# GLU of a state-space branch computed between the attention's pairs instead of between the merge's blocks

**Profile.** One profiled execution on the slowest core, in us unless ns is written; L12 is line 12 of the kernel. 1 busy time (PEld: TensorE's weight loads), 2 busy tenths in 40 slices (PEclk: granted clock), 3 DMA queues, 4 the chain that ended last, 5 costly groups with the idle time before them and its releaser, 6 DMA issues.

```text
span 2002.2 us, 27360 instructions; the slowest of 8 cores (1972.6 to 2002.2 us)
## 1 busy us (share of the span) xinstructions
PE 1871.7 (93%) x9451; PEld 901.9 (45%) x9612; DVE 1135.2 (57%) x1498; ACT 627.7 (31%) x997; POOL 223.0 (11%) x215
## 2 busy tenths in 40 slices
PE   4999999985576999999999999999999999999998
PEld 1455666642232444444444444444444444444443
DVE  5777898744454677777776624334251525343344
ACT  2334676664352243333333312112030302111120
POOL 4443555410000000000010100000000000000000
PEclk8888999997797999999999999999999999999999
DMA  9924444485674643345449981202020111212011
GB/s 150 144 85 96 129 127 111 135 147 155 200 164 86 147 130 95 100 111 126 119 130 197 155 176 43 64 21 85 0 97 9 64 43 45 61 35 71 22 64 43
DMA packets 156631, 199.33 MB, mean 100 GB/s; under 512 B 56000, under 2 KB 128576, under 8 KB 153040
## 3 DMA queue, kind: packets, MB, share of 16 engines
q1 hardware_dynamic: 82816, 134.91, 20.7%
q0 software_dynamic: 62544, 49.03, 18.5%
q10 hardware_dynamic: 11136, 13.64, 2.0%
HBM read 167.79 MB, written 70.39 MB: 119 GB/s over the span
## 4 chain that ended last, share of the span: by engine, by line
PE 83%; DMA 9%; DVE 3%; issue 2%; ACT 1%; SPq 1%; POOL 0%; DVEq 0%; ACTq 0%; POOLq 0%
PE ps L1375 22%; PE ps L1385 22%; PE ps L1184 10%; PE ps L269 7%; PE ps L1207 5%; PE ps L262 3%; PE ps L252 3%; PE ps L1162 3%; PE ps L1192 3%; DMA bias<-bias_t 2%; DMA h_scratch<-xh 2%; DMA xT<-xT 2%; PE ps L1195 1%; PE ps L867 1%; DMA rec_scratch<-dcp 1%
## 5 line engine op out<-in xcount | busy, mean ns | idle before, releaser
L1375 PE MATMUL ps<-hT,wup 128*128 128x512 bf16 x2008 | 441.2, 379 | 3.4 <-DVE xh L1320 1.3
L1385 PE MATMUL ps<-wdn,a 128*128 128x512 bf16 x2007 | 441.2, 379 | 2.2
L1375 PEld LDWEIGHTS ps<-hT,wup 128*128 128x128 bf16 x2048 | 200.3, 98 | 243.1 <-issue 1.7
L1385 PEld LDWEIGHTS ps<-wdn,a 128*128 128x128 bf16 x2048 | 200.4, 98 | 241.6
L1396 DVE SCALAR_TENSOR_TENSOR a<-ps,sq 128x512 bf16<-128x512 f32 x256 | 173.8, 689 | 179.3 <-ACT sq L1418 178.7
L1418 ACT ACTIVATE sq<-ps 128x512 f32<-128x512 f32 x256 | 152.7, 597 | 283.7 <-PE ps L1375 275.4
L1404 DVE SCALAR_TENSOR_TENSOR xh<-xh,ps 128x512 f32<-128x512 f32 x64 | 44.0, 688 | 340.0 <-PE ps L1385 318.8
L1184 PE MATMUL ps<-xTb,wgt 128*128 128x512 bf16 x1007 | 230.4, 379 | 0.9
L269 PE MATMUL ps<-xT,wqk 128*128 128x512 bf16 x738 | 184.5, 395 | 1.9
L1184 PEld LDWEIGHTS ps<-xTb,wgt 128*128 128x128 bf16 x1024 | 100.3, 98 | 120.7
L1426 ACT ACTIVATE rstd<-mv 128x1 f32<-128x1 f32 x32 | 6.5, 203 | 452.7 <-DVE mv L1258 452.7
(11 more groups left out here) (169 smaller groups left out, 2002.8 us busy)
## 6 DMA issues: line engine op xcount, KB each, us to landing
xh<-x SPq DMA_DIRECT2D x32, 512.0 KB, 4.5
h_scratch<-xh SPq DMA_DIRECT2D x32, 512.0 KB, 2.9
xh<-h_scratch SPq DMA_DIRECT2D x32, 512.0 KB, 3.5
out<-xh SPq DMA_DIRECT2D x32, 512.0 KB, 2.6
v_scratch<-VSt ACTq DMA_DIRECT2D x24, 384.0 KB, 2.7
VV<-v_scratch SPq DMA_DIRECT2D x6, 1536.0 KB, 12.8
xTb<-xT POOLq DMA_DIRECT2D x8, 1024.0 KB, 11.3
wup<-w_up POOLq DMA_DIRECT2D x8, 1024.0 KB, 28.7
```

What stands on the lines that cost most here:

```text
L1375: m = e.matmul(bank[k % 8], wup[k // 4][:, kc, (k % 4) * 128:(k % 4 + 1) * 128], hT[b % 2][:, kc, :], start=kc == 0, stop=kc == 7)
L1385: m = e.matmul(bank[i], a1[:, kc, t * 128:(t + 1) * 128], wdn[oh * 4 + kc // 8][:, kc % 8, :], start=kc == 0, stop=kc == 31)
```

**Starting point.**

| | before |
|---|---|
| time, median of 3 (lowest to highest) | 1988.54 us (1987.89 to 1989.39) |
| profiled execution: span of its slowest core (all cores) | 2002.2 us (1972.6 to 2002.2) |
| PE busy in the span | 1871.7 us (93%) |
| DVE, ACT busy in the span | 1135.2 us (57%), 627.7 us (31%) |
| 430 to 640 us: PE, DVE, ACT busy; granted TensorE clock | 133.95, 102.27, 92.32 us; 0.80 |
| 640 to 1070 us (merge): PE, DVE, ACT busy; granted clock | 426.54, 327.79, 142.59 us; 1.00 |
| 1070 to 2002 us (MLP): PE, DVE, ACT busy; granted clock | 915.51, 383.44, 173.25 us; 1.00 |

**Reference program.**

```python
# h: (L, D) per core; q, k, v, u (ssm input), g (gates) are slices of h @ w_in
# B: dilated causal window attention, 3 groups x 4 heads of 64, mixed by softmax denominators
y_attn = (wts[..., None] * jnp.stack(outs)).sum(0).reshape(bsz, seqlen, 256)
# A: state space, GELU, GLU
y_ssm = jax.nn.gelu(s5_ssm(u, ...))                       # (L, 512)
glu_a, glu_b = jnp.split(y_ssm @ w_glu, 2, axis=-1)       # w_glu: (512, 1024)
y_ssm = glu_a * jax.nn.sigmoid(glu_b)
# merge, norm, MLP, norm
gate_ssm, gate_attn = jnp.split(jax.nn.sigmoid(g + b_gate), 2, axis=-1)
mix = (gate_ssm * (y_ssm @ w_ssm_proj) + gate_attn * (y_attn @ w_attn_proj)) @ w_out
h = layer_norm(ALPHA * h + mix, ln1_g, ln1_b)
ff = jnp.square(jax.nn.relu(h @ w_up)) @ w_down
h = layer_norm(ALPHA * h + ff, ln2_g, ln2_b)
```

**Modification.** The GLU products move from the merge into the attention. Two products stand for each of 32 gates; the 64 products are spread over pairs 12 to 91, between the scores of the next pair and the sums of the pair before, which are now taken one pair later. `PT` has four buffers instead of three. sigmoid(x) is written as (1 + tanh(x/2))/2: ScalarE takes tanh, VectorE multiplies (tanh + 1) with the other half, the factor 0.5 goes into the merge's last add. The result is stored to DRAM by ScalarE's queue and loaded back a block at a time. The GLU's input `YT` is loaded before the second pair of passes instead of after the first half. Reciprocals and normalisations come 4 and 10 pairs after their piece instead of 2 and 5, and those of the last three pieces partly in the first merge block. Weight loads are reordered on Pool's queue: the gate weights come after the biases of passes 2 to 4 and ahead of that of pass 5. In the merge the output projection's first two products start before the last merged column group is there. Many buffers get new addresses.

```diff
-    PT = [sb(f"PT{i}", (158 + i * 2) * KB, [2, 512], BF16) for i in range(3)]
+    PT = [sb(f"PT{i}", (158 + i * 2) * KB, [2, 512], BF16) for i in range(4)]
+    GLU0, GLU1 = 12, 92
...
+    def glu_parts(G):
+        n = GLU1 - GLU0
+        return range(64 * (G - GLU0) // n, 64 * (G + 1 - GLU0) // n) if GLU0 <= G < GLU1 else ()
+
+    def glu_product(e, x):
+        q, half = x // 2, 1 - x % 2
+        b, m_ = q // 4, q % 4
+        if x == 0:
+            e.wait_ge(d_wg, 16)
+            e.wait_ge(d_YT, 64)
+        if q:
+            e.wait_ge(s_ag if half else s_gl, q)
+        YTv = YT.rearrange("p k (t c) -> p k t c", t=8)
+        for kc in range(4):
+            c0 = half * 512 + m_ * 128
+            m = e.matmul(bank[6 + half], wg[:, kc, c0:c0 + 128], YTv[:, kc, :, b * 64:(b + 1) * 64], start=kc == 0, stop=kc == 3)
+        m.then_inc(s_pg, 1)
+
+    def glu_gate(e, q):
+        e.wait_ge(s_pg, 2 * q + 1)
+        if q:
+            e.wait_ge(s_gl, q)
+            store_glu(e, q - 1)
+        e.activation(sgs.rearrange("p (c t) -> p c t", t=8), bank[7].rearrange("p (t c) -> p c t", t=8),
+                     AF.Tanh, scale=0.5).then_inc(s_ag, 1)
+
+    def store_glu(e, q):
+        e.dma_start(out=y2_d[q // 4, :, q % 4, :], in_=y2st[q % 4]).then_inc(d_y2[q % 4], 16)
+
+    def glu_mult(e, q):
+        e.wait_ge(s_ag, q + 1)
+        if q >= 4:
+            e.wait_ge(d_y2[q % 4], 16 * (q // 4))
+        e.wait_ge(s_pg, 2 * q + 2)
+        e.scalar_tensor_tensor(y2st[q % 4].rearrange("p (c t) -> p c t", t=8), sgs.rearrange("p (c t) -> p c t", t=8), 1.0,
+                               bank[6].rearrange("p (t c) -> p c t", t=8), ALU.add, ALU.mult).then_inc(s_gl, 1)
 
     def pe_att(e):
         e.wait_ge(s_prV, 1)
         score_part(e, 0, 0)
+        for G in range(97):
+            if G < 95:
+                score_part(e, (G + 1) // 16, (G + 1) % 16)
+            for x in glu_parts(G):
+                glu_product(e, x)
+            if G:
+                pv_part(e, (G - 1) // 16, (G - 1) % 16)
...
+    def act_att(e):
+        exp_part(e, 0)
         for G in range(96):
             if G < 95:
-                score_part(e, (G + 1) // 16, (G + 1) % 16)
-            pv_part(e, G // 16, G % 16)
...
+                exp_part(e, G + 1)
+            for x in glu_parts(G):
+                if x % 2 == 0:
+                    glu_gate(e, x // 2)
...
     def dve_att(e):
-        for G in range(96):
+        for G in range(97):
             for n in range(8):
-                if G == acc_of_piece(n) + 2:
+                if G == acc_of_piece(n) + 4 and n < 6:
                     recip_piece(e, n)
-                if G == acc_of_piece(n) + 5:
+                if G == acc_of_piece(n) + 10 and n < 5:
                     norm_piece(e, n)
-            acc_part(e, G // 16, G % 16)
+            for x in glu_parts(G):
+                if x % 2:
+                    glu_mult(e, x // 2)
+            if G:
+                acc_part(e, (G - 1) // 16, (G - 1) % 16)
 
     def pool_att(e):
         e.wait_ge(s_py, 32)
-        e.wait_ge(d_vst[0], 192)
-        e.wait_ge(d_vst[1], 192)
         e.dma_start(out=wg, in_=kcp(w_glu_d)).then_inc(d_wg, 16)
-        e.dma_start(out=wsp, in_=kcp(wsp_d)).then_inc(d_wsp, 16)
-        gate_piece(e, 0)
-        gate_piece(e, 1)
         e.wait_ge(d_yg[0], 256)
         e.wait_ge(d_yg[1], 256)
-        load_xT(e, 0)
         e.dma_start(out=wap, in_=kcp(wap_d)).then_inc(d_wap, 16)
-        for rho in range(2, 6):
+        for rho in range(2, 5):
             e.wait_ge(s_sc, 16 * (rho - 1))
             load_bias(e, rho)
+        e.wait_ge(s_nrm, 8)
+        for q in range(4):
+            gate_piece(e, q)
+        e.wait_ge(s_sc, 64)
+        load_bias(e, 5)
         e.wait_ge(s_sc, 80)
-        gate_piece(e, 3)
-        load_up(e, 0)
+        load_xT(e, 0)
+        e.dma_start(out=wsp, in_=kcp(wsp_d)).then_inc(d_wsp, 16)
         e.wait_ge(s_pv, 80)
-        load_xT(e, 1)
+        e.dma_start(out=wout[0], in_=kcp(wout_d[:, 0:512])).then_inc(d_wout[0], 16)
...
     def pe_mix(e):
-        glu(0)
         for b in range(NB):
...
-            if b + 1 < NB:
-                glu(b + 1)
...
+            e.wait_ge(s_dm, 24 * b + 21)
+            out_part(0, 0, 7)
+            out_part(1, 0, 7)
             e.wait_ge(s_dm, 24 * (b + 1))
+            out_part(0, 7, 8)
+            out_part(1, 7, 8)
+            for o in range(2, 8):
+                out_part(o, 0, 8)
...
     def dve_mix(e):
-        glu(0)
...
-                e.tensor_tensor(mrg[:, m_, :], gs, ga, ALU.add).then_inc(s_dm, 1)
+                e.scalar_tensor_tensor(mrg[:, m_, :], gs, 0.5, ga, ALU.mult, ALU.add).then_inc(s_dm, 1)
...
                 if b == 0 and m_ == 0:
+                    norm_piece(e, 5)
+                    recip_piece(e, 6)
+                if b == 0 and m_ == 2:
                     norm_piece(e, 6)
-                if b == 0 and m_ == 1:
                     recip_piece(e, 7)
                 if b == 0 and m_ == 4:
                     norm_piece(e, 7)
-            if b + 1 < NB:
-                glu(b + 1)
```

More of the change, by code:

```diff
@@ L137, in build_program @@
     y_d = nc.dram_tensor("y_scratch", [8, 128, 2, 512], BF16, kind="Internal").ap()
+    y2_d = nc.dram_tensor("glu_scratch", [8, 128, 4, 512], BF16, kind="Internal").ap()
     h_d = nc.dram_tensor("h_scratch", [L, D], F32, kind="Internal").ap()
@@ L839, in build_program @@
     yst = [sb(f"yst{i}", (199 + i * 2) * KB, [1024], BF16) for i in range(2)]
-    YT = sb("YT", 6 * KB, [4, 4096], BF16)
+    YT = sb("YT", 70 * KB, [4, 4096], BF16)
+    wg = sb("wg", 166 * KB, [4, 1024], BF16)
+    sgs = sb("sgs", 197 * KB, [512])
+    y2st = [sb(f"y2st{i}", (203 + i) * KB, [512], BF16) for i in range(4)]
+    GLU0, GLU1 = 12, 92
+    d_wg, d_y2 = sem("d_wg"), sems("d_y2", 4)
+    s_pg, s_ag, s_gl = sem("glu_matmul"), sem("glu_tanh"), sem("glu_done")
     d_bias, d_qkr, d_vr, d_YT = sems("d_bias", 2), sems("d_qkr", 2), sems("d_vr", 2), sem("d_YT")
@@ L890, in pv_part @@
                 if t % nblk:
-                    prev = PT[G % 3][:, h, 128:256] if j else PT[(G - 1) % 3][:, h, 384:512]
+                    prev = PT[G % 4][:, h, 128:256] if j else PT[(G - 1) % 4][:, h, 384:512]
                     e.matmul(bk[:, h, j, :], vv[:, t - 1, h * 64:h * 64 + 128], prev, start=True, stop=False)
-                m = e.matmul(bk[:, h, j, :], vv[:, t, h * 64:h * 64 + 128], PT[G % 3][:, h, j * 256:j * 256 + 128],
+                m = e.matmul(bk[:, h, j, :], vv[:, t, h * 64:h * 64 + 128], PT[G % 4][:, h, j * 256:j * 256 + 128],
                              start=t % nblk == 0, stop=True)
         m.then_inc(s_pv, 1)
+    def glu_parts(G):
[30 more added lines that the diff above has]
+                               bank[6].rearrange("p (t c) -> p c t", t=8), ALU.add, ALU.mult).then_inc(s_gl, 1)
     def pe_att(e):
@@ L899, in pe_att, with exp_part @@
         score_part(e, 0, 0)
+        for G in range(97):
[5 more added lines that the diff above has]
+                pv_part(e, (G - 1) // 16, (G - 1) % 16)
+    def exp_part(e, G):
+        e.wait_ge(s_sc, G + 1)
+        if G >= 4:
+            e.wait_ge(s_pv, G - 2)
+        e.activation(PT[G % 4].rearrange("p h c -> p (h c)"), ps[:, G % 2 * 1024:G % 2 * 1024 + 1024], AF.Exp).then_inc(s_ex, 1)
+    def act_att(e):
+        exp_part(e, 0)
         for G in range(96):
             if G < 95:
-                score_part(e, (G + 1) // 16, (G + 1) % 16)
-            pv_part(e, G // 16, G % 16)
-    def act_att(e):
-        for G in range(96):
[L907 to L910, removed]
+                exp_part(e, G + 1)
+            for x in glu_parts(G):
+                if x % 2 == 0:
+                    glu_gate(e, x // 2)
+        e.wait_ge(s_gl, 32)
+        store_glu(e, 31)
     def acc_part(e, rho, s):
@@ L1022, in sp_att @@
         load_v(1)
+        e.wait_ge(s_py, 32)
+        e.wait_ge(s_un, NU)
+        for i in range(2):
+            e.wait_ge(d_vst[i], 192)
+            e.wait_ge(d_yg[i], 256)
+        for kc in range(4):
+            e.dma_start(out=YT[:, kc, :], in_=yd_d[kc * 128:(kc + 1) * 128, :]).then_inc(d_YT, 16)
         for rho in (2, 3):
@@ L1035, in sp_att @@
                 y_out(e, 3)
-                e.wait_ge(d_yg[0], 256)
-                e.wait_ge(d_yg[1], 256)
-                e.dma_start(out=YT, in_=kcp(yd_d)).then_inc(d_YT, 16)
                 load_qk(5)
@@ L1043, in sp_att @@
                 load_y(e, 1)
+                load_glu(e, 0)
+            if n == 6:
+                e.wait_ge(s_pv, 96)
+                load_glu(e, 1)
         y_out(e, 7)
@@ L1050, in build_program @@
     xh = [sb(f"xh{i}", (46 + i * 4) * KB, [D]) for i in range(4)]
-    wg = sb("wg", 70 * KB, [4, 1024], BF16)
-    wsp = sb("wsp", 78 * KB, [4, 1024], BF16)
+    wsp = sb("wsp", 102 * KB, [4, 1024], BF16)
     wap = sb("wap", 190 * KB, [2, 1024], BF16)
     hbf = [sb(f"hbf{i}", (166 + i * 2) * KB, [D], BF16) for i in range(2)]
```

(82 more changed lines are left out.)

**Predicted.** Attention was taken as bound by pairs and small-DMA waits, the merge by TensorE. Savings of 13 (attention), 10 (first GLU) and 48 us (merge), with a few for evictions, made about 75 us: 1913 us, range 1888 to 1943 us.

**Outcome.** Run time went down by 0.53%.

The changed kernel takes 1980.18 us (median of 20 executions, 1972.51 to 2289.46 us) against 1989.24 us for the kernel before (20 executions, 1986.68 to 2007.10 us): ratio 0.9947, 95% interval 0.9925 to 0.9968. So the change is worth about 10 us, not 75.

A forecast was written before the change was run, and what follows sets the result against it.

The forecast's parts named there:

- forecast 48 us shorter: Merge: the GLU products of seven blocks, 6.91 us each, leave TensorE's path, 48 us less.
- TensorE alone set the pace there: Merge, 640 to 1070 us: TensorE is busy 427 of 430 us, so work removed from it shortens the stage.
- forecast some 25 us shorter: Attention with first GLU: attention ends some 13 us earlier, and 10 us of first GLU behind it go.
- The pace of the attention's pairs: Attention: GLU products in 80 pairs add 0.69 us each, so a pair goes from 1.33 to about 2.0 us.
- The term for waits: Attention: 20 us left for waits, as most earlier waiting would lie under the products or beside sums taken later.
- two other waits: Within the 20 us: GLU input a few us late at its first pair; first merge block needing later normalised pieces.
- the way to the slower side: Attention, ScalarE: exp and tanh alternate tables, two loads per gate, 82 us, ending near 2005 us; chance of slower 0.04.

**Why the prediction was wrong.**

The main cause: in both stages the change puts short transfers that TensorE's path needs behind or beside loads of 1 MB and more that cast to bf16, and these hold them up. Forecast were 75 us less; measured were 1980.2 us against 1989.2 us, ratio 0.9947 (0.9925 to 0.9968). With these loads started later or behind the short ones, and the merge's gate weights cut to an eighth, the kernel took 1942.5 us. The runs named here read the MLP's input by a plain load instead of a transposing one; the changed kernel with that alone took 1985.5 us.

**The merge, forecast 48 us shorter, became 23.5 us shorter (465.4 to 441.9 us, median over the cores).** That TensorE alone set the pace there and would give back the GLU's 6.91 us a block was right: with the loads that cast to bf16 started one column group later and nothing else changed, the merge took 413.8 us on the median core, 51.6 us less than before the change, and the kernel fell from 1985.5 to 1958.7 us. The step that failed is the silent one, that taking TensorE work out of a stage bound by TensorE uncovers nothing else, and that the loads which the change rearranges cost nothing there. At the end of each block the last tile of h (128 tokens) has to be stored and x loaded over it before VectorE can add the output product. Before, the next block's GLU products lay over that round trip and VectorE waited at most 2.6 us for x in the whole merge; after, it waited 28.9 to 45.9 us, core by core. The round trip itself is short enough: what made it late were the xT block and the MLP's up weights, issued within 4 us of it, with which a 512 KB store took 9.4 us and not 2.7. Shifting them by about 19 us brought the wait to 2.4 us or less on every core, so contention is shown to be the cause, not the length of the round trip. The same edit took away the spread between the cores (430.5 to 450.3 us became 413.6 to 415.2 us).

Most of it stands at block ends to which the change itself had moved up weights: 24 to 39 us of the wait, core by core. At the two ends with the xT block alone, as before the change, it was 3 to 8 us in all, and at the one end with no such load nothing. So the GLU's removal opened the gap, and the new place of the up weights filled most of it; that the up weights left in their old place would have cost only those 3 to 8 us is read from this and was not run.

**The attention, forecast some 25 us shorter up to the first product with the GLU result, became 6.8 us longer (221.8 to 228.6 us).** The pace of the attention's pairs was right: 2.0 us were forecast, 1.83 to 1.99 us measured. The term for waits was mis-sized. TensorE's waits did fall, from 66 to 78 us before to 38 to 48 us after (395 to 665 us, core by core), but 20 us were allowed, and on the profiled core they are 41 us (14.6 for the last bias, 11.2 for the GLU result, 11.7 for sums that VectorE takes up late, about 4 in smaller ones), with its granted clock at 0.61 in the 20 us around the longest. That the last bias now queues behind the gate weights had been seen, but went into the 20 us together with two other waits, against a load that took 41.5 us. With the gate weights cut to an eighth that wait is gone, the attention is 12.9 us shorter and the kernel takes 1972.1 instead of 1985.5 us. With the bias merely loaded ahead of them it took 1990.9 us: the wait moved to the denominators' transfers of 4 KB, which took 10 to 11 us beside the xT, branch and output weight loads that come behind the gate weights. So this order of the loads did not mend it; less bulk did, and only for the bias. The change itself forces the gate weights into that stretch, since their new place is the first half of the accumulators, which is free only after that half is normalised. The waits are some 21 us over the 20 allowed, of the 32 us that the attention missed its forecast by; the other 10 or so, the time at a lower clock among them, are not taken apart.

**A table load for each change between exp and tanh**, the way to the slower side, did not happen: one load in the attention, 1.28 us.

**What stays open.** With the loads moved and the gate weights cut, the kernel takes 1942.5 us, 43 us less than without these edits and still 29 us above the forecast of 1913 us. The attention then takes 214.2 us and TensorE still waits about 18 us for sums that stand behind reciprocals and normalisations in VectorE's order; whether those round trips would be short without the remaining loads (queries and values of the last pass, xT, branch and output weights) was not tried. That the wait for the GLU result is the store beside two 1 MB loads is read from the trace; it fell from 8 to 15 us to 2 to 4 us where those loads were moved together with two other edits, but also to 5 to 8 us where they stayed and only the bias was loaded first. They were not moved alone, so their part is not shown.

**What to carry to other kernels.**

Before work is taken off a busy engine, list what runs under it: a store and reload of a ring's row, or a round trip through DRAM, that nobody waits for today may be covered by just that work. Then look at what the other queues issue at the same moment: a bulk load triggered by "the block's last product is done" starts exactly when the block's last results go out, and starting it one step later cost nothing in the merge and gave 27 us. Prefetches that are given a new place by the change belong on that list too: here most of the merge's wait stood where they had been put. And where a stretch is full of bulk loads, moving one short load ahead can only move the wait (the attention took 234.2 us against 234.3), while fewer bytes shortened the stretch (221.4 us).

**What the runs showed of the hardware.**

- Transfers are stretched by far more than their own size when bulk cast loads run: 4 KB of denominators took 10 to 11 us beside them and 1.5 us at best, a 512 KB store 9.4 us beside three such loads, up to 7.4 us beside one and at most 2.7 us beside none. They are on different queues (SP's and Pool's). The Trainium skill, "DMA: Bandwidth & Descriptors", section "Issuing engines are not separate DMA queues", says that transfers of all issuing engines end on the same 16 DMA engines and interleave; the trace agrees, with the engines' share at 1.13 while SP's transfers of 512 KB took 8.6 us.
- On one queue a small load waits for what stands ahead: 128 KB of bias landed after 41.5 us behind 4 MB of gate weights, after at most 13.5 us behind an eighth of them, and after at most 11.9 us ahead of them.
- VectorE's product took 688 ns when it read PSUM in steps of 64 elements and wrote in order, where before the change it took 2608 ns reading PSUM in order and writing bf16 in steps of 8 elements (a plain product then, a product with a sum after; a product of the same size with all operands in order takes 692 ns).
